# Weight places that open at other loads, and row sets taken one by one through the second attention's projections

### Which function is being tuned?

```python
u = rms_norm(x, norm_mix[l])
q, k, v, qi, ki, wi, s_in, g_a, g_b = jnp.split(u @ w_in[l], offsets, axis=-1)
y_a = sparse_attention(q, k, v, qi, ki, wi * idx_w_scale, rel_bias)   # index scores, top 128 keys, softmax
y_b = s5_branch(s_in, ...)                                            # complex scan over the tokens, GLU
z = jax.nn.sigmoid(g_a) * (y_a @ w_branch_a[l]) + jax.nn.sigmoid(g_b) * (y_b @ w_branch_b[l])
x = x + z @ w_out[l]
x = x + cross_attention(rms_norm(x, norm_cross[l]), rms_norm(mem, norm_mem[l]),
                        w_cross_q[l], w_cross_kv[l], w_cross_o[l])    # 4 heads of 128, softmax
x = x + conv_ffn(rms_norm(x, norm_ffn[l]), w_up[l], ffn_conv_w[l], ffn_conv_b[l], w_down[l])
return rms_norm(x, norm_final)
```

### What does the change do?

Four places open earlier. `X2_SLOT` (in the activations' area) opens at unit 51; `PAST_SLOT`, `TABLE_SLOT` and `TURN_SLOT` (in the S5 area, whose parts are laid out anew so that three places lie in what dies first) at units 66, 70 and 74. The late places open at unit 84 and the two that remain of the S5 area at unit 96. The number of places at the end is the same (18). GpSimd builds its last table in other tiles (`third`), and before its last states. The memory's input has two places in place of three, so its third and fourth quarter are loaded by the weight queue, each behind the quarter that used the place. From the last three units of wo on, each row set goes by itself: wo, cq, logits, softmax, co and the first three units of up interleave by set.

```diff
-S5_SLOTS, LATE_SLOTS, MEM_SLOTS = 5, 2, 2
+S5_SLOTS, LATE_SLOTS, MEM_PLACES = 2, 2, 2
 X_SLOT = RING
 TAIL_SLOT = X_SLOT + 1
-FIRST_S5 = TAIL_SLOT + 1
-FIRST_LATE = FIRST_S5 + S5_SLOTS
-FIRST_MEM = FIRST_LATE + LATE_SLOTS
-SLOTS = FIRST_MEM + MEM_SLOTS
+X2_SLOT = TAIL_SLOT + 1
+PAST_SLOT = X2_SLOT + 1
+TABLE_SLOT = PAST_SLOT + 1
+TURN_SLOT = TABLE_SLOT + 1
+FIRST_LATE = TURN_SLOT + 1
+FIRST_S5 = FIRST_LATE + LATE_SLOTS
+MEM_SLOT = FIRST_S5 + S5_SLOTS
+OPENS = ([0] * RING + [UNITS["values"][1] + RING + 1] * 2 + [UNITS["values"][3] + RING + 3]
+         + [AT["gb"] + PAST_SLOT + i for i in (0, 4, 8)] + [AT["wa"] + FIRST_LATE - 3] * LATE_SLOTS
+         + [AT["glu"] + FIRST_S5 - 5] * S5_SLOTS + [END["m"] + MEM_SLOT])
 def open_slots(u):
     ring = list(range(RING))
-    if u < END["gb"]:
-        return ring + [X_SLOT, TAIL_SLOT] if u > UNITS["values"][1] + RING and STREAM[u][0] != "values" else ring
-    if STREAM[u][0] == "m":
+    if STREAM[u][0] in ("values", "m"):
         return ring
-    late = list(range(FIRST_LATE, FIRST_MEM)) if u >= AT["wa"] + RING + 2 else []
-    s5 = list(range(FIRST_S5, FIRST_LATE)) if u >= AT["glu"] + RING + 2 + LATE_SLOTS else []
-    mem = list(range(FIRST_MEM, SLOTS if u < AT["up"] + KD else SLOTS - 1)) if u >= END["m"] + FIRST_MEM else []
-    return late + s5 + mem + ring + [TAIL_SLOT, X_SLOT]
+    more = [s for s in range(RING, len(OPENS)) if u >= OPENS[s] and (s < MEM_SLOT or u < AT["up"] + KD)]
+    return more + ring
...
+APART = 3
...
+MEM_LOADS = {i: next(u for u in LOADS if BEFORE[u] is not None and BEFORE[u] >= UNITS["m"][(i - 1) * QUARTER - 1])
+             for i in range(MEM_PLACES, 4)}
...
-        shapes = ([[ST * 2 * GC]] * 2 + [[2, ST, 2 * GC]] + [[2, SB, P]] * 6 + [[2, SB, PRE * 2 * GC]] + [[4, ST, LO]]
-                  + [[2, SB, PRE, 2 * GC]] + [[4, ST, HI]] + [[2, SB, WIN]])
+        shapes = ([[ST * 2 * GC]] * 2 + [[2, SB, P]] + [[2, SB, PRE, 2 * GC]] + [[2, SB, PRE * 2 * GC]] + [[4, ST, HI]]
+                  + [[4, ST, LO]] + [[2, SB, P]] + [[2, ST, 2 * GC]] + [[2, SB, P]] * 4 + [[2, SB, WIN]])
         s5_area = sb("s5_area", [sum(int(np.prod(a)) for a in shapes)])
-        bb_re, bb_im, cc, bbt, pw, pw_t, cs, bu, spin, s5t, lo, vsum, hi, xs = carve(s5_area, *shapes)
+        bb_re, bb_im, pw_t, vsum, s5t, hi, lo, cs, cc, bbt, pw, bu, spin, xs = carve(s5_area, *shapes)
...
-        mem_places = 3 * 2 * QUARTER * M
+        mem_places = MEM_PLACES * 2 * QUARTER * M
         slots = ([ring[:, i, :] for i in range(RING)]
-                 + [x_area[:, 0:WIDE]] + [late[:, 0:WIDE]] + [s5_area[:, i * WIDE:(i + 1) * WIDE] for i in range(S5_SLOTS)]
+                 + [x_area[:, 0:WIDE]] + [late[:, 0:WIDE]] + [x_area[:, WIDE:2 * WIDE]]
+                 + [s5_area[:, i * WIDE:(i + 1) * WIDE] for i in range(3)]
                  + [late[:, more + i * WIDE:more + (i + 1) * WIDE] for i in range(LATE_SLOTS - 1)] + [keys_area[:, 0:WIDE]]
-                 + [x_area[:, i * WIDE:(i + 1) * WIDE] for i in (1, 3)])
+                 + [s5_area[:, i * WIDE:(i + 1) * WIDE] for i in range(3, 3 + S5_SLOTS)] + [x_area[:, 3 * WIDE:4 * WIDE]])
...
+            def piece(name, units, per, width, lhs, banks, s, which):
+                for i in which:
+                    w = need(units[i])
+                    for k in range(i * per, (i + 1) * per):
+                        for g in range(G):
+                            at = (k % per * G + g) * width
+                            ins = mm(banks[s][S * g:S * (g + 1), 0:width], lhs(s, k), w[:, at:at + width],
+                                     k == 0, k == len(units) * per - 1)
+                    if s == SETS - 1:
+                        ins.then_inc(sem("units_done"), 1)
+                    elif i == len(units) - 1:
+                        ins.then_inc(sem(f"{name}_set"), 1)
+            def run(name, units, per, width, lhs, banks, sets=range(SETS), side={}, ready=lambda s: None, first=0, last=None):
                 tiles = len(units) * per
-                for k in range(tiles):
+                for k in range(first * per, tiles if last is None else last * per):
...
+                last=KD - APART)
+            def wo_set(s):
+                piece("wo", UNITS["wo"], 1, T, lambda s, k: sig_b[:, k, START[s]:START[s] + S], wo_bank, s, range(KD - APART, KD))
+            wo_set(0)
+            wo_set(1)
+            turn_set("cross", 0, 0)
+            wo_set(2)
...
+            copied(pe, "cross0")
+            cq_set(0)
+            turn_set("cross", 0, 2)
+            next_norm("cross_norm", SETS)
+            copied(pe, "cross1")
+            cq_set(1)
+            copied(pe, "cross2")
+            cq_set(2, range(2))
+            b = fill("cross_logits0")
+            cross_logits(b, 0)
+            ended(cross_logits(b, 1), "cross_logits0")
+            cq_set(2, range(2, 4))
+            cross_prob(0)
+            cross_prob(1)
+            cross_out(0)
+            cross_out(1)
+            b = fill("cross_logits1")
+            ended(cross_logits(b, 2), "cross_logits1")
+            co_set(0)
+            cross_prob(2)
+            co_set(1, range(2))
+            cross_out(2)
+            co_set(1, range(2, XH))
+            turn_set("ffn", SETS, 0)
+            co_set(2)
+            turn_set("ffn", SETS, 1)
...
+                elif SLOT[u] == X2_SLOT:
+                    sp.wait_ge(sem("units_done"), UNITS["values"][3] + 1)
+                elif SLOT[u] == PAST_SLOT:
+                    sp.wait_ge(sem("ends_done"), SB)
+                elif SLOT[u] == TABLE_SLOT:
+                    sp.wait_ge(sem("turns_ready"), 2)
+                elif SLOT[u] == TURN_SLOT:
+                    sp.wait_ge(sem("turns_ready"), 2)
+                    sp.wait_ge(sem("states_ready"), 2)
                 elif SLOT[u] == FIRST_S5:
                     sp.wait_ge(sem("gelu_done"), 1)
                 elif SLOT[u] == FIRST_LATE:
                     sp.wait_ge(sem("heads_turned"), KVH * SETS)
-                elif SLOT[u] == FIRST_MEM:
+                elif SLOT[u] == MEM_SLOT:
                     used(sp, "m")
+                for i, first in MEM_LOADS.items():
+                    if u == first:
+                        sp.dma_start(mem_raw[:, i % MEM_PLACES, 1, :, :], memt[:, QUARTER * i:QUARTER * (i + 1), :]).then_inc(
+                            sem(f"mem_in{i}"), 16)
                 load(u)
-                if u == UNITS["m"][QUARTER - 1] + RING + 2:
-                    sp.wait_ge(sem("units_done"), UNITS["m"][QUARTER - 1] + 1)
-                    sp.dma_start(mem_raw[:, 0, 1, :, :], memt[:, 3 * QUARTER:, :]).then_inc(sem("mem_in3"), 16)
...
-                act.wait_ge(sem("units_done"), UNITS["values"][2 * i + 3] + 1)
+                act.wait_ge(sem("units_done"), UNITS["values"][2 * i + 5] + 1)
...
             turns(2)
+            past_ends(3)
+            turns(3)
             past(3)
-            turns(3)
```

More of the change, by code:

```diff
@@ L237, in layer @@
         more = WIDE + 2 * SETS * T
-        mem_places = 3 * 2 * QUARTER * M
+        mem_places = MEM_PLACES * 2 * QUARTER * M
         slots = ([ring[:, i, :] for i in range(RING)]
-                 + [x_area[:, 0:WIDE]] + [late[:, 0:WIDE]] + [s5_area[:, i * WIDE:(i + 1) * WIDE] for i in range(S5_SLOTS)]
+                 + [x_area[:, 0:WIDE]] + [late[:, 0:WIDE]] + [x_area[:, WIDE:2 * WIDE]]
+                 + [s5_area[:, i * WIDE:(i + 1) * WIDE] for i in range(3)]
                  + [late[:, more + i * WIDE:more + (i + 1) * WIDE] for i in range(LATE_SLOTS - 1)] + [keys_area[:, 0:WIDE]]
-                 + [x_area[:, i * WIDE:(i + 1) * WIDE] for i in (1, 3)])
+                 + [s5_area[:, i * WIDE:(i + 1) * WIDE] for i in range(3, 3 + S5_SLOTS)] + [x_area[:, 3 * WIDE:4 * WIDE]])
         rest = queries
         oc_rows, oc_t, squares = carve(rest, [SETS * P], [SETS * P], [T])
-        mem_raw, mem_parts = (a[:, WIDE:WIDE + mem_places].rearrange("p (b n k m) -> p b n k m", b=3, n=2, k=QUARTER)
+        mem_raw, mem_parts = (a[:, 2 * WIDE:2 * WIDE + mem_places].rearrange("p (b n k m) -> p b n k m", b=MEM_PLACES, n=2, k=QUARTER)
                               for a in (x_area, x_area_parts))
-        kct = x_area[:, MEM_SLOTS * WIDE:MEM_SLOTS * WIDE + XH * M].rearrange("p (h m) -> p h m", h=XH)
-        vct = x_area[:, MEM_SLOTS * WIDE + XH * M:MEM_SLOTS * WIDE + XH * M + MT * XH * P].rearrange("p (t c) -> p t c", t=MT)
+        kct, vct = carve(x_area[:, 2 * WIDE:], [XH, M], [MT, XH * P])
         b_raw = keys_area[:, 0:2 * T].rearrange("p (n c) -> p n c", n=2)
@@ L271, in layer @@
         xprob_t = window[:, :, :].rearrange("p k t -> p (k t)")[:, 0:SETS * MT * P].rearrange("p (s m) -> p s m", s=SETS)
-        hidden, newest = carve(x_area[:, MEM_SLOTS * WIDE:], [FB, OWN], [2 * T])
+        hidden, newest = carve(x_area[:, 2 * WIDE:], [FB, OWN], [2 * T])
         taps = [relu[:, :, :].rearrange("p a c -> p (a c)"), window[:, :, :].rearrange("p k t -> p (k t)"), newest]
         gate = kit
```

(126 more changed lines are left out.)

### What does the profiler show before the change?

The page is one execution under the profiler, slowest core; times in us unless marked ns, Lnnn a source line. Parts: engine busy times, 40 slices in busy tenths (PEclk is TensorE's granted clock), DMA queues, the critical chain, the costliest instruction groups (busy, mean ns, idle before and its releaser), DMA issues.

```text
span 831.3 us, 19939 instructions; the slowest of 8 cores (823.9 to 831.3 us)
## 1 busy us (share of the span) xinstructions
PE 740.6 (89%) x9112; PEld 415.5 (50%) x9112; DVE 292.3 (35%) x485; ACT 142.4 (17%) x251; POOL 204.3 (25%) x300
## 2 busy tenths in 40 slices
PE   8999999999899889999859999999998896767664
PEld 7778888588678889545542333333322241111111
DVE  6973246787266656512222021313030032000001
ACT  7831212221043314220121010000000000000001
POOL 0788888953205000000000012121121032000000
PEclk9999999999799999999979999999999999999999
DMA  8969878889998698999999999999999999999994
GB/s 243 320 182 231 282 260 278 274 275 306 337 322 269 241 337 296 321 343 337 339 330 338 340 339 332 331 341 332 341 332 343 334 339 334 343 334 344 333 341 183
DMA packets 42260, 257.21 MB, mean 309 GB/s; under 512 B 4832, under 2 KB 4832, under 8 KB 14400
## 3 DMA queue, kind: packets, MB, share of 16 engines
q1 hardware_dynamic: 40032, 250.85, 89.9%
q10 hardware_dynamic: 2144, 5.10, 2.6%
HBM read 254.61 MB, written 1.18 MB: 308 GB/s over the span
## 4 chain that ended last, share of the span: by engine, by line
PE 38%; DMA 25%; DVE 2%; issue 1%; ACT 1%; SPq 0%; DVEq 0%; ACTq 0%
PE bank L387 37%; DMA s_area<-wstream 8%; DMA late<-wstream 8%; DMA ring<-wstream 5%; DMA x_area<-wstream 4%; PE bank L424 0%; DVE s_area L910 0%; SPq L859 0%; DVE late L910 0%; DVE s_rows L916 0%; ACT L1509 0%; DVE ring_parts L953 0%; DVE queries L1443 0%; DVE late L1499 0%; ACT queries L1756 0%
## 5 line engine op out<-in xcount | busy, mean ns | idle before, releaser
L1815 POOL TENSOR_TENSOR relu<-queries,par 128x1024 f32<-128x1024 f32 (+1 forms) x6 | 16.2, 2700 | 384.9 <-DVE queries L920 384.9
L1815 POOL TENSOR_TENSOR s_area<-s_area 128x512 f32<-128x512 f32 (+9 forms) x106 | 96.0, 906 | 31.9 <-ACT s_area L1512 24.0
L387 PE MATMUL bank<-ring,acc 128*32 128x512 f32 (+1 forms) x960 | 99.0, 550 | 4.2 <-DMA ring<-wstream 4.1
L387 PEld LDWEIGHTS bank<-window,ring 128*64 128x64 f32 x2560 | 80.9, 142 | 19.3 <-issue 18.4
L387 PE MATMUL bank<-window,ring 128*64 128x66 f32 x2560 | 85.9, 228 | 4.1 <-issue 4.1
L387 PE MATMUL bank<-x_area_parts,ring_parts 128*128 128x256 f32 (+1 forms) x352 | 81.6, 344 | 2.1 <-DVE ring_parts L953 2.1
L387 PE MATMUL bank<-s_area,acc 128*32 128x512 f32 (+1 forms) x624 | 67.6, 576 | 1.7 <-DMA s_area<-wstream 1.7
L387 PE MATMUL bank<-ring_parts,x_area_parts 128*128 128x512 f32 x224 | 66.4, 401 | 2.3 <-DVE ring_parts L946 1.9
L953 DVE TENSOR_TENSOR ring_parts<-ring,ring_parts 128x1024 fp32r<-128x1024 f32 (+2 forms) x39 | 43.0, 1106 | 66.0 <-ACT ring_parts L1512 65.6
L387 PEld LDWEIGHTS bank<-ring,acc 128*32 128x32 f32 x960 | 30.2, 110 | 67.7 <-issue 53.2
L387 PEld LDWEIGHTS bank<-x_area_parts,ring_parts 128*128 128x128 f32 x352 | 54.4, 193 | 18.0 <-issue 7.5
(11 more groups left out here) (268 smaller groups left out, 900.2 us busy)
## 6 DMA issues: line engine op xcount, KB each, us to landing
ring<-wstream SPq DMA_DIRECT2D x106, 1024.0 KB, 21.5
s_area<-wstream SPq DMA_DIRECT2D x50, 1024.0 KB, 32.5
late<-wstream SPq DMA_DIRECT2D x26, 1024.0 KB, 26.4
x_area<-wstream SPq DMA_DIRECT2D x24, 1024.0 KB, 29.4
ring<-wstream SPq DMA_DIRECT2D x23, 512.0 KB, 10.1
keys_area<-wstream SPq DMA_DIRECT2D x11, 1024.0 KB, 30.9
late<-xt SPq DMA_DIRECT2D x16, 256.0 KB, 15.1
ring<-wstream SPq DMA_DIRECT2D x8, 336.0 KB, 13.0
```

Source lines behind the costliest of these rows:

```text
L387: return nc.tensor.matmul(out_, lhs, rhs, start=start, stop=stop)
L1815: return nc.gpsimd.tensor_tensor(out_, a, b, op)
```

### What were the times without the change?

| | |
|---|---|
| median of 2 runs | 833.43 us (833.41 to 833.44) |
| profiled execution | 833.25 us, span 831.3 us on its slowest core |
| spans of the 8 cores | 823.9 to 831.3 us |
| busy, share of the span | TensorE 740.6 us (89%), VectorE 292.3 (35%), GpSimd 204.3 (25%), ScalarE 142.4 (17%) |
| DMA | 257.21 MB, 309 GB/s on average; weight queue 89.9% of 16 engines |
| TensorE waits for weights | 20.8 + 15.0 + 7.7 + 5.4 + 3.7 us |
| chain that ended last | 38% TensorE, 25% DMA |

### What did the forecast say?

TensorE was taken to bound the kernel up to about 327 us, the transfers from there to the end. Unit 94 and a half-size m unit (4.6 us), about 1 us under way and 2.5 us idle gave 8 us: 825.5 us, range 820 to 832.

### Did it help?

Change in run time: -0.48%.

With the change the kernel takes 830.8 us (median of 43 runs) against 833.81 us (42 runs) before. The ratio is 0.9952, with a 95% interval of 0.9935 to 0.9969: 4.0 us less, clear of the noise, and half of the 8 us that were forecast.

What follows compares the result with a forecast made beforehand.

Steps and rivals of the forecast that it cites:

- The transfers are the limit to the end: Behind about 327 us the transfers, at a share of 1.00, set the pace to the end, even during the cross-attention.
- by nothing else: Over the whole kernel, the end moves only by what the transfers gain before 327 us; forecast gain 8 us.
- all else has landed: At unit 96, everything issued before it was taken to have landed by 315.7 us, so that it starts then.
- 5.6 us of transfers that are done by then: By 315.7 us: unit 94 and a half-size m unit (4.6 us), plus about 1 us of earlier units under way.
- 2.5 us of idle share behind it: Behind 315.7 us, where unit 96 starts: some 2.5 us of idle transfer share, counted as gain.
- the three stretches that the forecast named: 285 to 292, 313 to 320 and 320 to 327 us, said to leave about 6.7 us of transfers unused.
- The row sets one by one count 0: In 416 to 437 us they shorten TensorE's 8.9 us of idle time, but nothing waits for it: 0 us.
- 838 us: Time forecast if queue waits at units 66 to 74 and the memory's late quarters idle the transfers another 5 us.
- the other side: Risk of less gain: queue waits at units 66 to 74, memory's late quarters behind a full queue; 838 us.

### Why the prediction had the direction right and the size wrong

**The main cause.** The kernel ends when the weights have been moved, and the places that open early let the weight queue run further ahead: 97.7 MB are moved by 340 us against 96.6, and these 1.16 MB are 3.4 us at 336 GB/s. That lead is the gain. With three of the four early places opened late, and all the rest of the change kept, the kernel was as slow as before (ratio 1.001), and with the row sets one by one alone too (1.0002); with all of it the ratio was 0.9952, and 0.9955 in a second session. Whether the lead lasts to the end depends on the cross-attention and on the clock. Without the row sets one by one, in a session with a granted clock of 0.92 to 0.95 on every core, it was lost again (1.0033, slower than before), while the whole change with one place opened later took 0.9949 beside it. In the second session cores above 0.97 kept it without the row sets (mean span 821.4 us before, 818.3 with the places alone, 818.2 with the whole change) and cores below 0.96 did not (822.8 before, 825.9). In the runs that gave the 4.0 us, 272 of 304 cores (38 runs of eight) were above 0.97. So the early places brought them, and how much of the 4.0 us needed the row sets is not shown.

**"The transfers are the limit to the end, and the end moves by what they gain before 327 us and by nothing else."** The first half holds. In the last 265 us after the change TensorE is busy for 203 us and the DMA engines for a share of 0.96, as before. The Trainium skill, HBM Reference, section Specifications (TRN2), has about 358 GB/s for each core when both cores of a memory domain stream. The trace agrees with a limit near it: 328 to 344 GB/s in every slice from 18 to 39 of 40, before and after. "By nothing else" fails: with the early places alone the lead was there at 340 us (97.9 MB, against 97.0 with the row sets alone), and the transfers then stood idle for 6.3 us in 440 to 500 us.

**"At 315.7 us, when VectorE writes gelu_done, all else has landed and unit 96 starts; the gain is 5.6 us of transfers that are done by then and 2.5 us of idle share behind it, 8 us."** This is the step that made the number wrong. It took the time of gelu_done, and with it TensorE's pace, from the kernel before and from its slowest core alone, as if the change left it where it was. After the change gelu_done came at 316.4 us in the mean of the cores, where it had been 311.0: 5.5 us later. Of the two terms, the lead measured 1.1 MB at 320 us (90.0 to 91.1 MB), 3.4 us in place of 5.6. The idle share behind brought nothing: on the slowest core 2.5 us of 313 to 327 us stayed idle (3.3 before), for unit 96 could not be issued until 319.86 us, and in the mean 320 to 340 us had 0.3 us to gain and kept 0.4. The slowest core was also a poor guide to what there was to fill: the three stretches that the forecast named had 6.8 us of idle share on it and 2.6 in the mean. The assumption that all else has landed came close: the queue had stood for 7.0 us at gelu_done on each of the eight cores, and the last load ahead of it landed 2.0 us behind gelu_done in the mean.

Why gelu_done is later: TensorE idled for 5.0 us on nothing that the profile names between 225 and 316 us, against 2.6 before, and its granted clock in 260 to 280 us was 0.91, against 0.98. The early places cause it: with none, one, three and four of them open early gelu_done came at 309.8, 310.6, 314.8 and 316.2 us in one session. The new order on GpSimd does not (with that order and one early place it came at 310.6), and the 12 us for which the queue now stands on the scan states explain little (with that place opened at unit 83 it came at 314.8 us, at the same ratio, 0.9949). No run had four early places and gelu_done at its old time, so how much of the missing 4 us a later TensorE cost stays open.

**"The row sets one by one count 0, for the transfers are full there."** As a term of the sum this held where it was read, at a clock above 0.97 (818.3 us without them and 818.2 with them in the mean core). As a rule it failed: at the lower clock the kernel with the early places alone was slower than before (1.0033). A DMA share of 1.00 in 416 to 437 us says nothing of how near the transfers are to running dry. Before, the queue stood there for 17.2 us with every place full, and what it had issued lasted 12.6 us longer than the stop in the mean. With the early places alone loads land sooner and TensorE comes later: 0.7 us was left, and the share fell to 0.44 for 7 us on the slowest core. With the row sets one by one the long stop falls apart in two, and the tighter of them leaves 8.3 us. Two cores of that profile had a clock of only 0.84 and 0.85 in 400 to 500 us, and their transfers were idle for at most 0.5 us in 440 to 500 us.

**"The queue stops at units 66 to 74, the memory's late quarters make TensorE stop; 838 us."** Two stops came (3.6 us at unit 66 and 12.3 us at unit 74), and did little: with the longest taken away the ratio stayed at 0.995. The way to the other side was a different one, the lead that runs into full places in the cross-attention. It cost 2.7 us over the kernel before where it was seen (ratio 1.0033).

**The number.** 825.5 us was forecast for a kernel at 833.4, 8 us less; by the ratio it fell by 4.0 us, and the medians were 833.81 and 830.8.

### What carries over to other kernels?

A busy share of 1.00 shows that transfers are the limit now, not by how much: read at each long stop of the queue when it goes on, and when the last load ahead of the stop lands. The difference is the slack, and a change that moves loads ahead spends it. A lead that lasts at one granted clock can be lost at the other, so look at the cores' clocks before two sessions are compared. Where a semaphore's time stands in the sum, ask what the change does to the engine that sets it, and read it on all cores: its mean moved here by more than the whole gain.

### What was not expected of the hardware?

- With more loads ahead TensorE is later, though it waits for no semaphore: its gaps without a named cause between 225 and 316 us grew from 1.6 to 3.0, 4.2 and 5.8 us with 0, 1, 3 and 4 early places. They lie at the same instruction in different kernels (behind the sixth matmul of sixteen, 0.85 us before and 2.49 after). And 294 of 300 of them, over all profiles, ended 1.1 to 1.6 us behind the end of a 16 KB load of the instruction queue. So, as far as traces can tell, TensorE stands there for its next instructions; why these come later with more weight loads under way, no run here isolated. The Trainium skill, Runtime: NRT & Kernel Launch, section Instruction fetch mechanics, says that each sequencer fetches its instructions through a DMA queue of its own, and that crossing a block is "mostly hidden". The trace agrees in that most of the 12 loads a core in this stretch brought no gap; those that did cost 2.6 us a core before the change and 5.0 after.
- Such a gap can cost more than its length: behind 2.49 us on core 6 a group of 64 matmuls took 3.79 us instead of 2.09, at a granted clock of 0.50. The Trainium skill, TensorE: Matmul & The Clock Gate, section "What's actually happening", has the same two levels, 1.2 and 2.4 GHz, and says that idleness brings the lower one; the trace agrees: behind the gap of 0.85 us in the kernel before the clock stayed at 1.00, and behind 2.49 us it was 0.50.
